# Two layers of a network on one core: the heads' logarithms get another target, and products with the roots another place

### What does this kernel compute?

```python
q = (_rms(c_q, g_q_latent) @ w_uq).reshape(B, S, N_HEADS_MLA, QK_HEAD_DIM)
...
q = _rms(q, g_q_head)          # y = x * rsqrt(mean(x * x) + EPS) * g
k = _rms(k, g_k_head)
q = jnp.concatenate([q[..., :QK_NOPE_DIM], _rope(q[..., QK_NOPE_DIM:], pos)], axis=-1)
k = jnp.concatenate([k[..., :QK_NOPE_DIM], _rope(k[..., QK_NOPE_DIM:], pos)], axis=-1)
y_a = _mla_attention(q.transpose(0, 2, 1, 3), k.transpose(0, 2, 1, 3), v.transpose(0, 2, 1, 3))
```

### Which lines change?

The logarithm of turns 1 to 3 is written to tiles 78 to 81, where the squares were, instead of over the roots (73 to 76); so the wait for the products with the old roots (`hd_scaled`) moves from the logarithm to the exponential, and the squares wait for the exponential that reads these tiles. A logarithm of one column, placed ahead of the wait for the sums, loads the table. On VectorE, `nope_scaled` of the next turn moves from behind the softmax's products to right behind the maxima, and `fold_squares` from ahead of the softmax's products to right behind them.

```diff
             def head_squares(hp):
                 if hp:
                     act.wait_ge(hd_ss, hp)
+                if hp >= 2:
+                    act.wait_ge(hd_rt, hp)
...
             def head_log(hp):
 
+                if hp:
+                    nc.scalar.activation(SM[:, 12:13], TINY, ACT.Ln)
                 act.wait_ge(hd_ss, hp + 1)
+                nc.scalar.activation(tiles(78 if hp else 73, 4), flat("CCAA"[hp]), ACT.Ln, bias=TINY, scale=1.0 / 192)\
+                    .then_inc(hd_ms, 1)
+
+            def head_exp(hp):
+
+                act.wait_ge(hd_ms, hp + 1)
                 if hp:
                     act.wait_ge(hd_scaled, hp)
-                nc.scalar.activation(tiles(73, 4), flat("CCAA"[hp]), ACT.Ln, bias=TINY, scale=1.0 / 192).then_inc(hd_ms, 1)
-
-            def head_exp(hp):
-
-                act.wait_ge(hd_ms, hp + 1)
-                nc.scalar.activation(tiles(73, 4), tiles(73, 4), ACT.Exp, scale=-0.5).then_inc(hd_rt, 1)
+                nc.scalar.activation(tiles(73, 4), tiles(78 if hp else 73, 4), ACT.Exp, scale=-0.5).then_inc(hd_rt, 1)
...
                 if hp < 2:
                     rope_gains(hp + 2)
+                if hp < 3:
+                    nope_scaled(hp + 1)
                 lo(2 if hp else 1)
-                if hp < 2:
-                    fold_squares(hp + 2)
                 dve.wait_ge(p_act, hp + 1)
...
                 ins.then_inc(p_dve, 1)
+                if hp < 2:
+                    fold_squares(hp + 2)
                 if hp < 3:
-                    nope_scaled(hp + 1)
                     rope_scaled(hp + 1)
```

### What does the profiler show before the change?

The page is one execution under the profiler, slowest core; times in us unless marked ns, Lnnn a source line. Parts: engine busy times, 40 slices in busy tenths (PEclk is TensorE's granted clock), DMA queues, the critical chain, the costliest instruction groups (busy, mean ns, idle before and its releaser), DMA issues.

```text
span 2526.3 us, 30539 instructions
## 1 busy us (share of the span) xinstructions
PE 2445.6 (97%) x11620; PEld 2004.5 (79%) x11620; DVE 1791.6 (71%) x1739; ACT 1081.9 (43%) x1240; POOL 222.4 (9%) x397
## 2 busy tenths in 40 slices
PE   4899999999999999999999999899999999999999
PEld 3679448888888888879997778778888888888887
DVE  6878877888888888778785446765688555555565
ACT  2035125444444444464346557544544444444443
POOL 4412210111111111001110000000011000000000
PEclk8899999999999999999999999999999999999999
DMA  9999996898899888648985554355598555555654
GB/s 367 382 337 356 403 347 215 311 327 314 314 319 329 315 319 326 203 153 286 342 286 167 167 167 150 102 199 187 197 328 287 184 195 187 191 191 188 210 185 150
DMA packets 291262, 643.01 MB, mean 255 GB/s; under 512 B 21883, under 2 KB 34749, under 8 KB 290269
## 3 DMA queue, kind: packets, MB, share of 16 engines
q1 hardware_dynamic: 234512, 436.45, 50.9%
q0 software_dynamic: 56096, 205.02, 21.7%
q10 hardware_dynamic: 556, 0.18, 0.0%
HBM read 639.47 MB, written 2.13 MB: 254 GB/s over the span
## 4 chain that ended last, share of the span: by engine, by line
PE 84%; DVE 6%; DMA 5%; ACT 4%; issue 1%; POOL 0%; DVEq 0%; ACTq 0%; POOLq 0%
PE PS L1765 82%; DMA R<-in_w_ada 5%; DVE R L1082 2%; ACT WHI L576 1%; DVE WLO L1062 1%; PE PS L1991 1%; PE PS L1886 1%; PE PS L1917 0%; PE PS L1907 0%; ACT L939 0%; ACT L584 0%; DVE R L1630 0%; ACT L931 0%; ACT L964 0%; ACT L929 0%
## 5 line engine op out<-in xcount | busy, mean ns | idle before, releaser
L1062 DVE TENSOR_TENSOR WLO<-RAW,WHI 128x1024 fp32r<-128x1024 f32 x760 | 929.3, 1224 | 612.4 <-ACT WHI L576 610.1
L576 ACT ACTIVATE WHI<-RAW 128x1024 fp32r<-128x1024 f32 x760 | 805.1, 1061 | 1120.9 <-PE PS L1765 1105.2
L1765 PE MATMUL PS<-WHI,H 128*128 128x512 f32 x4064 | 1263.1, 392 | 8.4 <-DVE WLO L1062 5.0
L1765 PEld LDWEIGHTS PS<-WHI,H 128*128 128x128 f32 x4064 | 754.9, 188 | 177.3 <-DVE WLO L1062 15.9
L1765 PE MATMUL PS<-WLO,H 128*128 128x512 f32 x2032 | 791.9, 390 | 0.0
L1082 DVE SCALAR_TENSOR_TENSOR R<-R,CA 128x1024 f32<-128x1024 f32 x326 | 417.2, 1280 | 41.4 <-DMA R<-in_w_ada 34.6
L1765 PEld LDWEIGHTS PS<-WLO,H 128*128 128x128 f32 x2032 | 381.4, 188 | 80.9
L1765 PE MATMUL PS<-WHI,HID 128*128 128x512 f32 x1280 | 395.3, 390 | 0.0
L510 POOL DMA_DIRECT2D R<-in_w_ada x284 | 150.2, 529 | 1595.3 <-DVE R L1079 557.5
L1765 PEld LDWEIGHTS PS<-WHI,HID 128*128 128x128 f32 x1280 | 239.3, 188 | 49.1
L1765 PE MATMUL PS<-WLO,HID 128*128 128x512 f32 x640 | 249.1, 389 | 0.0
(11 more groups left out here) (231 smaller groups left out, 1237.0 us busy)
## 6 DMA issues: line engine op xcount, KB each, us to landing
R<-in_w_ada POOLq DMA_DIRECT2D x348, 512.0 KB, 6.7
RAW<-in_w_in SPq DMA_DIRECT2D x88, 1024.0 KB, 5.7
RAW<-in_w_ffn_in SPq DMA_DIRECT2D x88, 1024.0 KB, 5.0
RAW<-in_w_ffn_gate SPq DMA_DIRECT2D x44, 1024.0 KB, 6.9
RAW<-in_w_ffn_up SPq DMA_DIRECT2D x44, 1024.0 KB, 5.3
RAW<-in_w_ffn_down SPq DMA_DIRECT2D x44, 1024.0 KB, 8.6
RAW<-in_w_ffn_out SPq DMA_DIRECT2D x44, 1024.0 KB, 5.0
RAW<-in_w_out SPq DMA_DIRECT2D x32, 1024.0 KB, 6.8
```

Of the source, the lines that this page charges most:

```text
L576: nc.scalar.activation(WHI[j][:, :, :], RAW[slot][:, 2 * half:2 * half + 2, :], ACT.Copy)\
L1062: nc.vector.tensor_tensor(WLO[j][:, :, :], RAW[slot][:, 2 * half:2 * half + 2, :], WHI[j][:, :, :].bitcast(F32), ALU.subtract).then_inc(lo ...
L1765: return nc.tensor.matmul(o, a, b, start=start, stop=stop, skip_group_check=True)
```

### What were the times without the change?

| what | value |
|---|---|
| median of 3 runs | 2530.14 us (2529.48 to 2530.22) |
| the profiled execution: its time / its span | 2528.01 / 2526.3 us |
| TensorE matmul busy | 2445.6 us, 97% |
| VectorE busy | 1791.6 us, 71% |
| ScalarE busy | 1081.9 us, 43% |
| mean TensorE clock granted | 0.991 |

### What did the forecast say?

TensorE was taken to bound attention's four turns. Waits 2.5 + 2.5 us and scores 1.4 + 1.7 us give 8.1 us, against about 1 us for the later subtraction: net -7 us, 2523.3 us, range 2521.8 to 2526.0.

### Faster or slower?

The kernel needs nearly the same time, 0.33% less.

The changed kernel takes 2520.55 us (median of 7 runs, 2520.11 to 2522.57), the kernel before 2529.48 us (7 runs, 2526.70 to 2530.22). The ratio is 0.9967, with a 95% interval of 0.9956 to 0.9977: 0.33% faster, 5.8 to 11.1 us of 2529.48. The two profiled executions took 2520.12 and 2528.01 us, 7.89 us apart, with spans of 2518.4 and 2526.3 us.

The account below looks back on a forecast made before the run.

Parts of the forecast that it names:

- The waits: TensorE ahead of the scores of turns 1 and 2: logarithm about 2.5 us sooner, some 0.6 us of each wait left.
- The clock: Scores of turns 1 and 2: so short a gap should leave TensorE's clock up, giving back 1.4 + 1.7 us.
- The low part: Turn 0: VectorE's low-part subtraction, and TensorE with it, about 1 us later; in turns 1 and 2 products fit idle time.
- The early table load: ScalarE: a tiny logarithm, estimated 0.2 us, loads the table inside 2.70 us of idle time before the head logarithm.
- VectorE's new order: VectorE: four products with the roots, about 0.4 us apart, ahead of a low-part subtraction; folded squares later, before sums are due.
- The stages behind: After the four turns: bound by TensorE, so the end should move as much as the net -7 us.
- The way to a slower kernel: Sums wait for later folds; products delay the subtraction 1 to 1.6 us in three turns: 2534 us; chance of slower 0.03.

Follow-up runs that it names:

- first repeat: The kernel before, unchanged, executed once more with a profile: 2528.05 us.

### Why was the prediction right or wrong?

**The main cause.** In two of attention's four turns the heads' logarithm no longer waits for VectorE's products with the old roots, and TensorE, whose scores must wait for that logarithm, gets it 2.6 us sooner in each: its waits fell from 3.07 and 3.08 to 0.48 us, and the scores behind them from 4.31 and 4.61 to 2.94 us, as the clock no longer fell. Giving the logarithm another target (with the waits that follow from it, and the tiny logarithm) and leaving VectorE's order as it was took the kernel to 2520.38 us, the whole change to 2520.55 us; the kernel before, timed beside them, took 2529.88 and 2529.48 us.

**The waits: right.** The forecast was that 2.5 us of each wait would go and about 0.6 us remain. The two waits fell from 3.07 and 3.08 us to 0.48 us each.

**The clock: right in kind, mis-sized, and this is where the prediction missed.** It said that so short a gap should leave the clock up and give back 1.4 + 1.7 us. The clock did stay at 1.00, and the scores fell to 2.94 us. But these sizes were read from one execution of the kernel before, which took 2528.01 us, while the sum was taken off the median on record, 2530.14 us: the profiled execution was one in which the clock cost little. When the same kernel was traced again it took 2531.12 us; its waits were equally long, its turns began at the same place (1566.36 us against 1566.39), and its scores took 5.75 us each at a granted clock of 0.50, so that the clock's share was 5.62 us instead of 3.04. The level of 0.50 is the lower of TensorE's two, 1.2 GHz; the 0.63 and 0.67 that the prediction read were means over a stretch in which the clock came back on the way, and in turn 2 fell only after the scores had begun. The Trainium skill, page "TensorE: Matmul & The Clock Gate", section "What's actually happening", says of the number of matmuls that run slow before the clock is up that it is "run-variable"; the traces agree, with 1.4 us against 2.8 us lost by the same 18 matmuls of the same turn.

The stretch of the four turns took 78.3, 78.5 and 81.3 us in three executions of the kernel before, and 71.0 and 71.1 us in two of the changed one. The change therefore saved 7.3 us against one execution and 10.3 us against another. The measured 8.9 us between the medians lies between them, and the median of 2520.55 us fell 1.25 us below the forecast's range of 2521.8 to 2526.0 us. The rest of the sum held for the execution from which it was read: it came to about 7 us (2530.14 less 7 is 2523.1, where the forecast wrote 2523.3), the two profiled stretches lie 7.32 us apart, and with the same 6.84 us taken off 2528.01 us it would have given 2521.2 us. How much of the 2.1 us between that execution and the median was the clock's, and how much came from the start of the span, no trace shows.

**The low part: right.** About 1 us was given to VectorE's subtraction that makes a low part and now stands behind four products in turn 0; TensorE's wait for it grew from 0.27 to 1.20 us. In turns 1 and 2 the products fitted into idle time, as forecast: no low part holds TensorE there.

**The early table load: wrong as a reason.** The prediction credited the tiny logarithm with bringing the table load forward, at an estimated 0.2 us (it took 0.20 us). With the tiny logarithm left out of the changed kernel it took 2520.94 us, and the waits were 0.39 us, not longer but 0.1 us shorter. In the kernel before, the load started 0.07 us after VectorE's last product with the roots, right behind ScalarE's wait for these products. With that wait gone and no tiny logarithm the load started 0.02 us behind the eviction ahead of it, 0.7 us before the sums were there: it doesn't stand behind the wait for the sums. In the changed kernel the load took 1.28 us and the next instruction began 0.01 us behind it. The Trainium skill, page "ScalarE: Activation LUTs", section "What ACT_TABLE_LOAD costs", has about 1283 ns for the load, which the trace agrees with, and a drain of about 1380 ns besides, which doesn't show here; the measurement decides.

**VectorE's new order: counted rightly as a cost.** With this order alone (products with the roots ahead of the low part, folds behind the softmax's products), and the logarithm as before, the kernel took 2523.87 us, since the waits shrank to 1.57 and 1.48 us and the clock stayed up. On top of the new target it lengthens the way from turn 0's scores to turn 1's by 0.86 us (19.17 to 20.03 us), through the later low part, and shortens that from turn 1's to turn 2's by 0.48 us (18.91 to 18.43 us), where a wait of 0.20 us for a low part goes. The turns get 0.37 us longer in the traces, too little for the medians to show.

**The stages behind: right.** From turn 3's last products to the end the traces have 881.6 us before and 881.7 us after.

**The way to a slower kernel**, in which the sums wait for the later folds, didn't come: no wait of TensorE for a fold shows in the turns.

### What carries over to other kernels?

A profile is one execution. Where its own time lies 2 us off the median, and a term of the sum rests on a clock that falls and returns, give that term a range and read the clock in short windows, rather than as the mean of the stretch. When an instruction that needs a table waits for two semaphores, see which wait its table load stands behind: here the load started 0.07 us after the slower of the two was met, and with that wait gone it became early without another instruction. Before adding reorderings to a fix, measure the fix alone; here one half of the change carried all of it.

### What did the runs show of the hardware that I had not expected?

- Around TensorE's waits of 3.04 to 3.08 us the clock fell to 0.50, four times before the wait was over and, in turn 2 of the profiled execution before and of its first repeat, only some 0.9 us into the scores. It came back some 2.8 us into turn 1's scores in one execution and not within their 5.75 us in another, in the same program at the same place. After waits of 1.57, 1.48 and 0.48 us it stayed at 1.00.
- Behind the turns, the 881 us that TensorE bounds took 881.55 to 881.80 us in all eight traces; the times of this kernel spread at its start and where TensorE has stood idle.
